# A fused hybrid encoder step on eight cores: first weights by row blocks, memory input in halves, sample attention in pieces

### Which function is being tuned?

```python
# mix: one projection, then attention over the top 256 keys | chunked gMLP
h = rms_norm(x, g_mix_pre);  q, k, v, iq, ik, iw, zu, zv = split(h @ w_in)
score = sum_h iw[h] * relu(iq[h] @ ik.T) * scale      # indexer, decides the top k
attn  = softmax(q @ k_sel.T * scale) @ v_sel          # prompt: 1024 keys; samples: 256 cached + 64
x = x + rms_norm(concat(attn, gelu(zu) * (w_s @ layer_norm(gelu(zv)) + b)) @ w_o, g_mix_post)
# memory cross-attention, 256 memory tokens
m = rms_norm(mem, g_mem_kv);  mk, mv = m @ w_mk, m @ w_mv
x = x + rms_norm(softmax(rms_norm(x, g_mem_pre) @ w_mq @ mk.T) @ mv @ w_mo, g_mem_post)
# feed-forward, 1024 -> 4096 -> 1024
x = x + rms_norm(relu(rms_norm(x, g_ffn_pre) @ w1)**2 @ w2, g_ffn_post)
```

### What was edited?

The three first weight tiles are no longer loaded as tiles of their own: each row block of x carries its 128 rows of them behind it (384 more columns), and ScalarE and GpSimd split them block by block. TensorE takes the blocks in order with all three products of each. The third x buffer lies in a weight slot. The memory input comes in two halves, and the two pairs of memory-key weights are issued ahead of the cached memory keys and values and of the core's own x. ScalarE's first instruction is a small copy from a constant. The samples' logits are taken in two pieces (three head pairs, then one) and their outputs per head pair, at other places among the prompt's. The cached v waits for the first stage's end. Two more warm-up matmuls (15 for 13).

```diff
-    sync.dma_start(x_in[:, n % XBUFS, :], x_t[n]).then_inc(xs_in[n % XBUFS], 16)
+        sync.wait_ge(first_lo_done, n - XBUFS + 1)
+    sync.dma_start(x_in[n % XBUFS][:], x_t[n]).then_inc(xs_in[n % XBUFS], 16)
...
-                weights(0)
-                rows(0)
-                weights(1)
-                rows(1)
-                rows(2)
-                weights(2)
-                for n in range(3, KD):
+                for n in range(KD):
                     rows(n)
-                    if n == 3:
-                        weights(3)
+                    if n in (3, 5):
+                        weights((n + 1) // 2)
...
                 sync.dma_start(k[:, :, SEQ:SEQ + PAST], cache_k).then_inc(cache_in, 16)
+                sync.wait_ge(start_mm, 1)
                 sync.dma_start(v[:, V_CACHE:V_SAMP, :], cache_v).then_inc(cache_in, 16)
...
                 sync.wait_ge(chunk_mm, chunk_at("zv", 1) + 1)
-                sync.dma_start(m_in[:], m_t).then_inc(m_in_s, 16)
+                for n in range(2):
+                    s = slice(n * KD // 2, (n + 1) * KD // 2)
+                    sync.dma_start(m_in[:, s, :], m_t[:, s, :]).then_inc(m_in_s[n], 16)
                 sync.dma_start(adm[:], adm_in).then_inc(adm_again, 16)
+
+                for d in range(13, MORE_FROM):
+                    weights(d)
                 sync.dma_start(cmk[:], cache_mk).then_inc(cm_in, 16)
                 sync.dma_start(cmv[:], cache_mv).then_inc(cm_in, 16)
                 sync.wait_ge(k_done, 2 * PAIRS)
                 sync.wait_ge(h_own_done, H_OWN)
                 sync.dma_start(x[:], x_own).then_inc(x_own_in, 16)
-                for d in range(13, NPAIRS):
+                for d in range(MORE_FROM, NPAIRS):
                     weights(d)
...
-                for n in range(SPLIT_SLOTS):
-                    split_low(n)
+                for n in range(KD):
+                    pool.wait_ge(first_hi_done, n + 1)
+                    pool.tensor_tensor(first_lo[:, n, :], x_in[n % XBUFS][:, ALL:ALL + FIRST * P], first_hi[:, n, :].bitcast(F32), ALU.subtract).then_inc(first_lo_done, 1)
...
-                split_high(0)
+                act.wait_ge(const_done, 3)
+                act.activation(c.ms[:], neg_half[:, 0:2], ACT.Copy)
                 act.wait_ge(gains_in, 16)
                 for n in range(KD):
                     act.wait_ge(xs_in[n % XBUFS], 16 * (n // XBUFS + 1))
+                    act.activation(first_hi[:, n, :], x_in[n % XBUFS][:, ALL:ALL + FIRST * P], ACT.Copy).then_inc(first_hi_done, 1)
-                    if n == 0:
-                        split_high(1)
-                        split_high(2)
...
-                        act.wait_ge(m_in_s, 16)
                         for kb in range(KD):
+                            act.wait_ge(m_in_s[kb // (KD // 2)], 16)
...
+                FIRST3 = ((first_hi, x_hi, x_hi_done), (first_hi, x_lo, x_lo_done), (first_lo, x_hi, first_lo_done))
+                ORDER = [(n, i, j) for n in range(KD - 1) for i in range(len(FIRST3)) for j in range(FIRST)] + [(KD - 1, i, j) for j in range(FIRST) for i in range(len(FIRST3))]
...
-                for j in range(PAIRS):
-                    pe.matmul(ps[0:ROWS_S, 7, 0:SKEYS], q_s[:, j * ROWS_S:(j + 1) * ROWS_S], k[:, j, SEQ:KEYS], start=(j == 0), stop=False)
-                pe.matmul(ps[0:ROWS_S, 7, 0:SKEYS], by_query[:], work_s[:], start=False, stop=True).then_inc(s_mm, 1)
+                sample_logits(0, 3)
                 for p in range(PAIRS):
                     transposes(2 * p)
                     if p < PAIRS - 1:
                         logits(p + 1)
+                    else:
+                        sample_outputs(2)
                     transposes(2 * p + 1)
+                    if p == 0:
+                        sample_logits(3, PAIRS)
+                        pe.matmul(ps[0:ROWS_S, 7, 0:SKEYS], by_query[:], work_s[:], start=False, stop=True).then_inc(s_mm, 1)
...
-                    if p == 3:
-                        pe.wait_ge(s_pt, 1)
-                        sample_outputs(0, 2)
-                        sample_outputs(2, PAIRS)
                     if p:
                         outputs(p - 1)
+                    if p == 2:
+                        sample_outputs(0)
+                        sample_outputs(1)
+                    if p == 3:
+                        sample_outputs(3)
```

More of the change, by code:

```diff
@@ L70 @@
 TILE = 1024
-T_IK = 0
-T_K = (2, 3, 8, 9)
 T_IQ = 4
+T_K = (8, 9)
 T_V = T_K[-1] + 1
@@ L85 @@
 TILES = T_W2 + NF
-SPLIT = (T_IK, *T_K, *range(T_V, T_V + 4))
+FIRST = 3
+SPLIT = (*T_K, *range(T_V, T_V + 4))
 SPLIT_SLOTS = 3
@@ L97 @@
 PER_BANK = 512 // OWN
-WARM_START, WARM_NORM = 13, 7
+WARM_START, WARM_NORM = 15, 7
 class Memory:
@@ L204, in build_program @@
     o_ = lambda name, shape: dram(name, shape, "ExternalOutput")
-    x_t, w_tiles = i_("x_t", [KD, P, ALL]), i_("w_tiles", [TILES - 1, P, TILE])
+    x_t, w_tiles = i_("x_t", [KD, P, ALL + FIRST * P]), i_("w_tiles", [TILES - T_IQ, P, TILE])
     x_own, m_t, gains = i_("x_own", [P, KD, OWN]), i_("m_t", [P, KD, NMEM]), i_("gains", [P, 7, KD])
@@ L250, in build_program @@
         low_s, su_s, rc_s = m.put("low_s", [ROWS_S, 1]), m.put("su_s", [ROWS_S, 1]), m.put("rc_s", [ROWS_S, 1])
+        w_at = m.at
         w = m.put("w", [P, FEW_SLOTS, 2, TILE])
@@ L262, in build_program @@
         assert vm.at <= v_at + 4 * V_CACHE * AW
+        vm = Memory(nc, v_at)
+        first_hi, first_lo = vm.put("first_hi", [P, KD, FIRST * P], F32R), vm.put("first_lo", [P, KD, FIRST * P], F32R)
         w2_at = m.at
@@ L281, in build_program @@
         a_at = m.at
-        x_in = m.put("x_in", [P, XBUFS, ALL])
+        x_in = [m.put(f"x_in{n}", [P, ALL + FIRST * P]) for n in range(XBUFS - 1)] + [Memory(nc, w_at).put("x_in_w", [P, ALL + FIRST * P])]
         sq_at = m.at
@@ L286, in build_program @@
         am = Memory(nc, a_at)
+        assert vm.at <= k_at
         ik_h, ik_l, iq_st = am.put("ik_h", [P, SEQ], F32R), am.put("ik_l", [P, SEQ], F32R), am.put("iq_st", [P, 2, PAIRS, OWNP], F32R)
@@ L294, in build_program @@
         z_hi, z_lo = ([halves[n < 2].put(f"{name}{n}", [P, HALF], F32R) for n in range(HALF_SLOTS)] for name in ("z_hi", "z_lo"))
-        assert am.at <= m.at, (am.at, m.at)
+        m.at = max(m.at, am.at)
         h_own = m.put("h_own", [P, KD, OWN + DEC])
@@ L348, in build_program @@
         m_in_s, m_squared, m_added, m_diag, m_power, h_m_done, h_own_done = (
-            sem("m_in"), sem("m_squared"), sem("m_added"), sem("m_diag"), sem("m_power"), sem("h_m_done"), sem("h_own_done"))
+            [sem(f"m_in{n}") for n in range(2)], sem("m_squared"), sem("m_added"), sem("m_diag"), sem("m_power"), sem("h_m_done"), sem("h_own_done"))
         chunk_mm, chunk_out, k_done, qs_done = sem("chunk_mm"), sem("chunk_out"), sem("k_done"), sem("qs_done")
@@ L406, in wait_tile @@
             d = n // 2
-            eng.wait_ge(w_in[SLOT[d]], 16 * SLOT[:d + 1].count(SLOT[d]))
+            eng.wait_ge(w_in[SLOT[d]], 16 * SLOT[2:d + 1].count(SLOT[d]))
         def used(n):
-            if n in SPLIT[:5]:
+            if n in T_K:
                 return ((lo_done, SPLIT.index(n) + 1),)
@@ L441, in slot_free @@
         def slot_free(eng, n):
[L443 to L444 removed]
+            eng.wait_ge(*((start_mm, 1), (start_mm, 1), (start_mm, 1), (k2_mm, 1), (chunk_mm, chunk_at("k", 2) + 1), (v_used, 1))[n])
         def spread_gain(gains_of, n0, n1):
@@ L459, in weights @@
                     s = SLOT[d]
[L460 to L463, removed]
+                    former = [e for e in range(2, d) if SLOT[e] == s]
+                    if d == FEW_SLOTS:
+                        sync.wait_ge(x_scaled, KD - XBUFS + 1)
+                        sync.wait_ge(x_squared, KD - XBUFS + 1)
+                        sync.wait_ge(first_lo_done, KD - XBUFS + 1)
                     if former:
@@ L472, in weights @@
                     room = w[:, s] if s < FEW_SLOTS else w_more[:, s - FEW_SLOTS]
-                    sync.dma_start(room, w_tiles[2 * d - 1:2 * d + 1].rearrange("t p n -> p t n")).then_inc(w_in[s], 16)
+                    sync.dma_start(room, w_tiles[2 * d - T_IQ:2 * d + 2 - T_IQ].rearrange("t p n -> p t n")).then_inc(w_in[s], 16)
                 def rows(n):
@@ L552, in _ @@
                 pool.tensor_tensor(col_rs[:], col_ms[:], neg_half[:, 0:NBLK], ALU.pow).then_inc(col_power, 1)
-                split_low(3)
+                split_low(0)
                 pool.wait_ge(ik_hi, 1)
                 pool.tensor_tensor(ik_l[:], ik[:, 0:SEQ], ik_h[:].bitcast(F32), ALU.subtract).then_inc(ik_lo, 1)
-                split_low(4)
+                split_low(1)
                 pool.wait_ge(iw_mm, 1)
@@ L562, in _ @@
                     pool.tensor_tensor(h_own[:, b0:b1, cols], h_own[:, b0:b1, cols], rb_all[:, o:o + size].unsqueeze(1).broadcast_to([P, b1 - b0, size]), ALU.mult).then_inc(h_own_done, 1)
-                split_low(5)
+                split_low(2)
```

(74 more changed lines are left out.)

10 lines of the change are left out of this document (2 added, 8 removed).

### Where does the old version spend its time?

How to read it: one execution, slowest core, us unless ns; L and a number is a source line. 1 busy time by engine, 2 the same in 40 slices (tenths; PEclk the granted TensorE clock), 3 DMA queues, 4 the chain that set the end, 5 groups by cost and what they waited for, 6 DMA issues and landing times.

```text
span 438.4 us, 6354 instructions; the slowest of 8 cores (432.6 to 438.4 us)
## 1 busy us (share of the span) xinstructions
PE 407.6 (93%) x2728; PEld 355.1 (81%) x2728; DVE 203.3 (46%) x317; ACT 103.1 (24%) x180; POOL 89.3 (20%) x86
## 2 busy tenths in 40 slices
PE   4899999999999999399899999899899999999993
PEld 4799989559888779386579876588799999999992
DVE  0695102689999999923750337616611110000103
ACT  3583133642100283603550001131110000000000
POOL 2500127085360080418010004202200000000000
PEclk8699999999999999889996999989999999999996
DMA  6978026057030029902960182269148898889801
GB/s 183 331 231 249 10 104 185 0 91 206 1 132 0 1 98 300 309 5 77 297 221 1 34 283 76 96 173 305 70 172 274 269 298 289 270 290 281 283 6 51
DMA packets 20092, 71.83 MB, mean 164 GB/s; under 512 B 1984, under 2 KB 2640, under 8 KB 19936
## 3 DMA queue, kind: packets, MB, share of 16 engines
q1 hardware_dynamic: 19632, 70.33, 51.2%
q0 software_dynamic: 432, 1.10, 0.7%
HBM read 69.77 MB, written 1.65 MB: 163 GB/s over the span
## 4 chain that ended last, share of the span: by engine, by line
PE 48%; issue 37%; DMA 6%; DVE 4%; POOL 2%; ACT 1%; SPq 0%; DVEq 0%; POOLq 0%
PE ps L1242 10%; PE ps L1147 8%; PE ps L1157 7%; DMA w<-w_tiles 6%; PE ps L1166 6%; PE ps L1298 3%; PE ps L1320 2%; PE ps L1462 2%; PE ps L1208 2%; PE ps L1263 2%; PE ps L1330 1%; DVE sq_sum L139 1%; DVE og L1064 1%; POOL rs L161 1%; DVE diag L166 1%
## 5 line engine op out<-in xcount | busy, mean ns | idle before, releaser
L1490 PE MATMUL ps<-h_t,w 128*128 128x136 f32 x384 | 45.0, 279 | 0.0
L1490 PEld LDWEIGHTS ps<-h_t,w 128*128 128x128 f32 x384 | 44.7, 190 | 0.0
L161 POOL TENSOR_TENSOR rs<-ms,neg_half 128x2 f32<-128x2 f32 x5 | 3.5, 704 | 189.8 <-DVE ms L156 189.8
L946 DVE MAX8 best<-work 128x8 f32<-128x1024 f32 x32 | 39.3, 1228 | 1.1
L1157 PE MATMUL ps<-y_g,w 128*128 128x136 f32 x320 | 38.1, 280 | 1.4 <-DVE y_g L1057 1.2
L1157 PEld LDWEIGHTS ps<-y_g,w 128*128 128x128 f32 x320 | 37.4, 190 | 1.7 <-issue 1.4
L948 DVE MATCH_REPLACE8 work<-best,work 128x1024 f32<-128x1024 f32 x32 | 38.7, 1209 | 0.0
L1157 PEld LDWEIGHTS ps<-y_g,w_more 128*128 128x128 f32 x256 | 30.1, 190 | 1.3 <-issue 1.0
L1157 PE MATMUL ps<-y_g,w_more 128*128 128x136 f32 x256 | 30.8, 280 | 0.3 <-DVE y_g L1057 0.2
L545 POOL TENSOR_TENSOR w_lo<-w,w_hi 128x1024 fp32r<-128x1024 f32 x9 | 22.4, 2495 | 33.6 <-ACT w_hi L678 33.6
L1107 DVE SCALAR_TENSOR_TENSOR relu_h<-ps,rb 128x408 f32<-128x408 f32 (+1 forms) x11 | 6.2, 569 | 42.1 <-PE ps L1157 42.1
(11 more groups left out here) (243 smaller groups left out, 746.4 us busy)
## 6 DMA issues: line engine op xcount, KB each, us to landing
w<-w_tiles SPq DMA_DIRECT2D x42, 1024.0 KB, 8.4
w_more<-w_tiles SPq DMA_DIRECT2D x14, 1024.0 KB, 10.0
x_in<-x_t SPq DMA_DIRECT2D x8, 548.0 KB, 6.4
m_in<-m_t SPq DMA_DIRECT2D x1, 1024.0 KB, 10.3
x<-x_own SPq DMA_DIRECT2D x1, 544.0 KB, 15.4
o_y<-x SPq DMA_DIRECT2D x2, 272.0 KB, 2.2
w<-w_tiles SPq DMA_DIRECT2D x1, 512.0 KB, 5.6
work<-adm SPq DMA_DIRECT2D x1, 512.0 KB, 7.2
```

Source lines behind the costliest of these rows:

```text
L946: dve.max(out=best[:], in_=work[:]).then_inc(topped, 1)
L1490: last = pe.matmul(ps[:, b, s], tile(t)[:, kb * P:(kb + 1) * P], h_t[:, f, :], start=(f == 0), stop=(f == NF - 1))
```

### What were the times without the change?

| | us |
|---|---|
| median of three runs (440.91 to 441.12) | 441.1 |
| the profiled execution's own time | 440.07 |
| its slowest core's span (cores: 432.6 to 438.4) | 438.4 |

### What did the forecast say?

TensorE, busy 93% of the span, was taken as the bound, so only its few waits and clock lost beside them could return. Opening 4, memory keys 5 and attention 0.7, written as about 9.5 us, gave 431.8 us, range 428.0 to 436.5.

### Faster or slower?

Faster: a run takes 2.9% less time than it did.

| | before | after |
|---|---|---|
| runs, us | 440.3 to 441.1 | 427.2, 427.9, 428.7 |
| profiled execution: time, slowest core's span | 440.07, 438.4 | 427.20, 425.5 |
| mean of the eight cores' spans | 436.4 | 423.1 |

The ratio of after to before is 0.9707 (95% interval 0.9682 to 0.9732): 12.9 us of 441.0.

A forecast was written before the change was run, and what follows sets the result against it.

The forecast's parts named there:

- the third term: Samples' attention: about 0.7 us comes back from TensorE's 1.6 us wait for the first probabilities.
- The opening, about 4 us: Kernel start: first matmuls 1 us earlier, no second gap (1.2 us), full clock sooner (1.7 us); about 4 us.
- The memory keys, about 5 us: TensorE's 7.0 us wait for memory-key weights: landing some 5 us earlier, about 2 us of wait stays, gain 5.
- A wait of 2 us: Ahead of the memory keys: squares and scalings of m_in end near 180, so about 2 us of wait stays.
- The samples' attention, 0.7 us: Samples' attention fills a 1.6 us wait for the first probabilities; perhaps 0.7 us comes back.
- The rival: Opening: longer row transfers arrive late, keeping half clock; memory keys gain only 2 us; 443 us; slower given 0.04.
- The last step: Behind attention: nothing there depends on an absolute time, so the sum of about 9.5 us stands.

### Why was the prediction right, and in one part only by its sum?

**The main cause.** The change made the kernel 12.9 us faster (441.0 to 428.1, ratio 0.9707) through three parts that add up: first weights that come with the row blocks of x, memory-key weights issued ahead of 1.5 MB of other transfers, and the samples' attention in pieces. In means over the cores, 3.9 us come from the opening, 5.4 from the memory keys and 3.6 from the end of attention. The opening alone took the kernel before from 439.5 to 435.2 us, and the attention's pieces alone from 439.3 and 441.1 to 434.5 and 435.3; the changed kernel with the memory part put back lost 4.8 us between the first q matmul and the logits. About half of it, some 6.2 us (1.8, 1.8 and 2.6 at the three places), is not waiting but TensorE's clock: busy at half speed, where the share of busy time shows nothing.

**The forecast** was 431.8 us in a range of 428.0 to 436.5. The three times of the changed kernel are 427.2, 427.9 and 428.7, and by the ratio it is 428.1, so that the range held by 0.1 us, which is luck. The direction was right, and the size of two of the three terms. The terms 4, 5 and 0.7 make 9.7, where the forecast wrote about 9.5 and took off 9.3; this is small beside the 3 us by which the third term was short.

**The opening, about 4 us: right, with a start that came less early.** Forecast were first matmuls 1 us earlier, one gap of 1.2 us less, and 1.7 us of clock. Measured in the mean of the cores: 0.5 us for the start (10.1 to 9.6), 1.6 for the gaps and 1.8 for the clock, 3.9 in all. The start gained less because one more copy, 0.51 us for the weights' high half, comes ahead of the first matmul; ScalarE itself began 0.8 us earlier, the 740 KB with x and weights having come 7.3 us after their issue on the profiled core. The gaps are gone on all cores. That TensorE runs at half clock until it has run without a gap for a while was half of the story: before, four of eight cores began at full clock and fell behind gaps; after, six of eight began at full clock and held it up to the stage's sums. And some of it was taken back: behind the 20 one-column sums near the stage's end, five of the eight cores fell to half clock, which none did in the kernel before, for about 1.5 us each; the stage ends at 46.8 us on the best core and 51.2 on the worst. Two more warm-up matmuls came with the change, and no run has them apart, so their share in the clock is open. Nothing was given back later: with the opening alone, the wait at the memory keys was 5.7 us, as it was (5.6).

**The memory keys, about 5 us: right in size, by two errors that cancel.** That the weights' issue would not move was right: 5.8 us behind the first q matmul in both. That a shorter queue ahead would land them sooner was right too: 9.2 us after the issue for 14.7, for the first pair in the mean of the cores. A wait of 2 us was forecast and 2.0 is the mean of the eight cores. But the forecast took the wait of the slowest core, 7.0, when the mean was 5.6: waiting gave 3.6 and not 5. And it put the clock behind the wait at nothing, which gave 1.8. The sum, 5.4, is near 5 by luck. After the long wait the first 32 memory-key matmuls took 9.10 us on the profiled core; after the short one 7.14. And the halves of the memory input did little of it: they were to bring its first squares 3 us earlier. These came 1.7 us earlier in the mean of the cores (9.2 to 7.5 us behind the first q matmul), 1.2 of it by the halves; with the input in one piece the wait grew by 0.8 us only, and the time, 428.5, stayed among those of the changed kernel (427.2 to 428.7).

**The samples' attention, 0.7 us: wrong, and this step made the forecast too cautious.** It said that the pieces fill the wait of 1.6 us for the first probabilities. That was not gained: waits of 0.2, 0.5 and 0.5 us stand there now, and the work up to the samples' transposes takes 15.40 us for 15.31. What changed lies at the end of attention and was on the page before as a clock digit of 6 in slice 22, which I did not follow up. There 24 matmuls of 16 columns ran in one go behind an idle 0.96 us, and TensorE fell to half clock (a mean of 0.54 and 0.60 from 230 to 238 us) under them and the outputs behind. With the pieces alone put into the kernel before, the clock stays at 1.00 there and the stretch from the first logits to the mix output's first matmul is 38.24 us for 42.24: 2.9 us of clock and the idle 0.96. Two more kernels say what of it does the work. With the idle time filled by other matmuls and the row of 24 kept, the clock fell on four cores of six; with the row cut into two of 12, and 0.34 us of idle time left, on none of eight, and the stretch was 38.56 us. So the long row can do it without idle time; whether the full idle time could do it without the long row is open. In the changed kernel the gain is 3.6 and not 4.0: on two of eight cores the clock fell earlier in attention, behind the three short waits, 1.6 us on each.

The Trainium skill, "TensorE: Matmul & The Clock Gate", Part 1 on the clock gate, says that the array runs at one of two rates according to how busy it has been of late; the trace has the two rates, 0.50 in the changed kernel's opening from 10.3 to 12.9 us and 1.00 from 20 to 40. It also says that how many matmuls run slow at a start varies from run to run of one kernel. The trace shows something alike among cores that run one program: the first nine matmuls took 1.75 us on six cores of the changed kernel, 2.35 on one and 3.09 on one, and behind the sums of the first stage five of eight fell to half clock, and three did not.

**The rival**, that longer row transfers in three buffers would starve TensorE, did not come about: behind its first matmul the opening has no wait on any core. The last step, that nothing behind attention depends on an absolute time, held: from the mix output's first matmul to the end it is 193.5 us before and 193.1 after.

### What carries over to other kernels?

Read the clock's digits before the waits: each one below 9 is a place where a change that removes no wait may still gain, and its price is the mean duration of the same matmuls there and elsewhere. Spread rows of narrow matmuls among wide ones, above all next to an idle gap; moving 12 of 24 was enough here, worth 3.7 us from the first logits to the mix output, part of it because the moved row also filled the gap. And take a wait's size from all cores: the profiled one is the slowest, and its 7.0 us were 5.6 in the mean.

### What did the hardware show that I had not expected?

- TensorE fell to half clock while the profile has it busy without a break: with no idle time ahead of the row of 24 matmuls of 16 columns, the prompt's outputs behind it still took 3.68 us in place of 1.97 on two cores, 2.7 on two, and 1.97 on two that run the same program.
- The same 20 one-column matmuls left the clock alone on all cores of the kernel before, and five of eight cores fell behind them once the stage began earlier and ran denser, with the opening alone (five of eight) as in the changed kernel. With the attention's pieces alone, where the opening is that of before, one core of eight fell too. Why there stays open; no kernel was run for it.
- Three waits of 0.21, 0.49 and 0.48 us with short work between them were enough on two of eight cores of the changed kernel: the eight matmuls behind them took 3.54 and 3.58 us for 1.99.
- With the memory part put back into the changed kernel, a wait of 4.6 us cost one core 3.0 us more through the clock (the 32 matmuls behind it took 10.11 us for 7.14). But the loss doesn't go by the wait's length alone: of the changed kernel's cores, the one that waited longest (3.5 us) kept its clock and took 7.14 us, and two that waited 2.0 and 2.4 us took 1.7 us longer from the memory keys to the logits than the other six.
